# Hybrid decoder block on eight cores: the first two key tiles from small pieces, five key tiles ahead of c and u, and 20 gather buffers

**Profiler page.** The page is one execution under the profiler, slowest core; times in us unless marked ns, Lnnn a source line. Parts: engine busy times, 40 slices in busy tenths (PEclk is TensorE's granted clock), DMA queues, the critical chain, the costliest instruction groups (busy, mean ns, idle before and its releaser), DMA issues.

```text
span 416.9 us, 3565 instructions; the slowest of 8 cores (411.3 to 416.9 us)
## 1 busy us (share of the span) xinstructions
PE 280.4 (67%) x1288; PEld 131.4 (32%) x1288; DVE 192.1 (46%) x475; ACT 92.0 (22%) x168; POOL 62.4 (15%) x70
## 2 busy tenths in 40 slices
PE   0799999999998999998715443506256543345563
PEld 0587245575233777334413111102011111011110
DVE  0625664524376000204941979478435444434544
ACT  2575813423045312002003011011000000000002
POOL 0000000000000000000450150603433212333200
PEclk9988889989899999999968595956876666686689
DMA  6999999995999999959599999999999999999991
GB/s 100 356 314 318 345 332 342 350 310 206 287 335 345 340 344 347 342 168 303 207 287 341 366 287 331 336 337 339 335 339 341 329 340 336 336 334 331 348 321 50
DMA packets 19602, 128.79 MB, mean 309 GB/s; under 512 B 2304, under 2 KB 2304, under 8 KB 5120
## 3 DMA queue, kind: packets, MB, share of 16 engines
q0 software_dynamic: 9504, 67.11, 47.8%
q1 hardware_dynamic: 9936, 61.44, 44.7%
q10 hardware_dynamic: 144, 0.00, 0.0%
HBM read 128.29 MB, written 0.26 MB: 308 GB/s over the span
## 4 chain that ended last, share of the span: by engine, by line
PE 48%; DMA 28%; DVE 11%; issue 8%; ACT 3%; POOL 1%; DVEq 0%; SPq 0%; POOLq 0%; ACTq 0%
DMA uv<-in_experts,expert 22%; PE bank L924 12%; PE bank L945 6%; PE bank L1191 6%; PE bank L946 6%; PE bank L947 6%; PE bank L1159 4%; DMA uv<-in_experts,last_rows 4%; DMA xT_raw<-in_x_turned 3%; DVE junk_d L877 2%; PE bank L940 2%; PE bank L1091 2%; PE bank L998 1%; DVE spread L888 1%; PE bank L952 1%
## 5 line engine op out<-in xcount | busy, mean ns | idle before, releaser
L1191 PE MATMUL bank<-uv,spread 128*64 128x512 f32 x256 | 84.6, 819 | 100.8 <-DVE spread L888 100.8
L877 DVE CUSTOM_DVE_ANT_0 junk_d<-uv,bank 128x1024 bf16<-128x1024 f32 x64 | 78.1, 1221 | 77.1 <-DMA uv<-in_experts,expert 73.9
L396 POOL DMA_INDIRECT uv<-in_experts,expert x62 | 58.5, 943 | 324.9 <-DVE expert L819 201.5
L1191 PEld LDWEIGHTS bank<-uv,spread 128*64 128x64 f32 x256 | 22.7, 188 | 162.0 <-DVE spread L888 117.9
L924 PE MATMUL bank<-ring,xT_own 128*64 128x512 f32 x192 | 47.5, 644 | 0.0
L587 ACT ACTIVATE hid<-dots,rs 128x4 f32<-128x4 f32 (+2 forms) x20 | 5.9, 296 | 156.2 <-DVE dots L877 156.2
L945 PE MATMUL bank<-xT_hi,kw_hi 128*128 128x512 f32 x64 | 27.7, 433 | 13.9 <-DVE xT_lo L635 13.5
L946 PE MATMUL bank<-xT_lo,kw_hi 128*128 128x512 f32 x64 | 26.9, 420 | 0.0
L947 PE MATMUL bank<-xT_hi,kw_lo 128*128 128x512 f32 x64 | 26.9, 420 | 0.0
L422 ACT ACTIVATE k_rot<-bank 32x512 f32<-32x512 f32 x32 | 18.9, 589 | 26.9 <-PE bank L947 21.9
L924 PEld LDWEIGHTS bank<-ring,xT_own 128*64 128x64 f32 x192 | 13.6, 144 | 28.7 <-issue 28.6
(11 more groups left out here) (183 smaller groups left out, 298.8 us busy)
## 6 DMA issues: line engine op xcount, KB each, us to landing
ring<-in_weights SPq DMA_DIRECT2D x47, 1024.0 KB, 13.0
late<-in_weights SPq DMA_DIRECT2D x4, 1024.0 KB, 22.3
xT_raw<-in_x_turned SPq DMA_DIRECT2D x4, 512.0 KB, 11.7
x_sb<-in_x_tok SPq DMA_DIRECT2D x4, 512.0 KB, 15.9
ring<-in_weights SPq DMA_DIRECT2D x2, 512.0 KB, 9.7
uv<-in_experts,expert POOLq DMA_INDIRECT x62, 19.4
rope_sb<-in_rope_k SPq DMA_DIRECT2D x1, 512.0 KB, 18.8
rows_sb<-in_rows SPq DMA_DIRECT2D x1, 512.0 KB, 13.4
```

Source lines behind the costliest of these rows:

```text
L396: pool.indirect_dma_start(out=dst, out_offset=None, in_=table, in_offset=bass.IndirectOffsetOnAxis(ap=rows, axis=0)).then_inc(landed, 16)
L877: v.tensor_tensor_reduce(junk_d[:], uv[:, s % GSLOTS, 0:D], xd, 1.0, 0.0, ALU.mult, ALU.add, accum_out=dots[:, s:s + 1]).then_inc(dot_done, 1)
L1191: last = pe.matmul(bank[half * OWN:(half + 1) * OWN, 1], w, uv[:, s % GSLOTS, D + half * HALF:D + (half + 1) * HALF], start=False, stop=s ...
```

**Old kernel.**

| what | value |
|---|---|
| three runs | 417.15, 416.3, 413.33 us; median 416.3 |
| the profiled execution | 418.77 us; its slowest core has a span of 416.9 us |
| spans of the eight cores | 411.3 to 416.9 us |
| mean granted TensorE clock | 0.817 to 0.839 |
| busy in the span: TensorE, VectorE, ScalarE, GpSimd | 280.4, 192.1, 92.0, 62.4 us |
| bytes by DMA | 128.79 MB: 61.44 MB by the hardware queue, 67.11 MB by the gathers |
| mean rate over the span | 309 GB/s |
| first matmul | 13.54 us |
| first gather issued, last dot product | 201.9 us, 407.7 us |

**Task.**

```python
xn = rms_norm(h, norm1_g)                                  # x: (1, 512, 1024) float32
cb, cc, cu, q, k, v, g_conv, g_attn = split(xn @ w_in)     # eight parts of 1024 columns
y_conv = (cb * causal_dwconv3(cc * cu)) @ w_out_conv
q, k = rotary(q), rotary(k)                                # 16 half heads of 64
y_attn = diff_attention(q, k, v) @ w_out_attn              # causal, softmax_1 - lam * softmax_2
h = h + (sigmoid(g_conv) * y_conv + sigmoid(g_attn) * y_attn) @ w_o
# PEER: 8 heads, each picks 16 of 16384 experts by product keys
xn = rms_norm(h, norm2_g)
s1, s2 = split_query(xn @ w_q) @ keys1.T, ... @ keys2.T    # 128 keys each
experts, gates = top16_of_sums(top16(s1), top16(s2))
act = gelu(einsum('td,thkd->thk', xn, u_tab[experts])) * gates
h = h + einsum('thk,thkd->td', act, v_tab[experts])
out = rms_norm(h, final_norm_g)
```

**Modification.** The first MB of key weights is stored in four pieces of 256 KB, which hold two features blocks (c) of both tiles each, and is started by the queue of ScalarE, while that of SyncE starts with x, in two pieces of 256 KB and three of 512 KB. Tiles 0 and 1 are computed together, c by c. The splits of tiles 2 and 3 go into the memory of x_hi, which is not yet in use. Third chunk of k is loaded ahead of c and u, and tile 4 is computed ahead of them; the row factors come later in tile 3. Seven more gather buffers are places of the ring, each taken once the routing weights in it are used; the buffers uv themselves go from 11 to 13. Banks of PSUM move accordingly.

```diff
-LOADS = chunks("k", [0, 1]) + [(n, i) for i in range(3) for n in "cu"] + chunks("k", [2]) + [("c", 3), ("u", 3)]
-LOADS += chunks("b") + chunks("k", [3]) + chunks("q") + chunks("gc") + chunks("ga")
+LOADS = chunks("k", [0, 1, 2]) + [(n, i) for i in range(CHUNKS) for n in "cu"]
+LOADS += chunks("k", [3]) + chunks("b") + chunks("q") + chunks("gc") + chunks("ga")
...
-KEY_TILE_BANKS = (0, 1, 2, 3, 0, 1, 0, 1)
-X_PARTS = 4
+KEY_TILE_BANKS = (0, 1, 2, 3, 5, 1, 2, 3)
+HALO_BANK = 0
+X_PARTS = (range(0, 1), range(1, 2), range(2, 4), range(4, 6), range(6, 8))
+K_PARTS = 4
+K_PART = CHUNK // K_PARTS
-GSLOTS = 11
+UV_SLOTS = 13
+GSLOTS = UV_SLOTS + RING
...
+        RING_ORDER = [RINGED.index((f"p{u}", part)) % RING for u in range(UNITS) for part in range(CHUNKS // 2)][1:]
+        def uv_slot(s):
+            n = s % GSLOTS
+            return uv[:, n] if n < UV_SLOTS else ring[:, RING_ORDER[n - UV_SLOTS]]
...
+        def key_tile(t):
+            if t in (2, 3):
+                return x_hi[:, 2 * (t - 2)], x_hi[:, 2 * (t - 2) + 1]
+            return kw_hi[:, t % 2], kw_lo[:, t % 2]
...
-            sp.dma_start(k_raw(0), weights[0][:, 0:K_TILE]).then_inc(chunk_sem("k", 0), 16)
-            for k in range(X_PARTS):
-                feats = slice(k * DC // X_PARTS, (k + 1) * DC // X_PARTS)
-                sp.dma_start(xT_raw[:, feats], x_turned[:, feats]).then_inc(xT_in[k], 16)
-            sp.dma_start(k_raw(1), weights[0][:, K_TILE:CHUNK]).then_inc(k0_in, 16)
+            for k, feats in enumerate(X_PARTS):
+                src = x_first[k].unsqueeze(1) if k < 2 else x_rest[k - 2]
+                sp.dma_start(xT_raw[:, feats.start:feats.stop], src).then_inc(xT_in[k], 16)
             for name, part in LOADS[1:]:
...
                     sp.dma_start(const_sb[:], consts).then_inc(const_in, 16)
+                if (name, part) == ("k", 2):
                     sp.dma_start(rope_sb[:], rope_k).then_inc(rope_in, 16)
                     sp.dma_start(xT_own[:], x_turned_own).then_inc(x_own_in, 16)
...
+                if UV_SLOTS <= s < GSLOTS:
+                    pool.wait_ge(w_used, sec_done(f"p{(s - UV_SLOTS + 1) // 2}"))
                 if s >= GSLOTS:
                     pool.wait_ge(y_mm, s - GSLOTS + 1)
-                gather(uv[:, s % GSLOTS], experts, ...)
+                gather(uv_slot(s), experts, ...)
...
-            act.dma_start(param_sb[:, 0:DC], params[:, 0:DC]).then_inc(g1_in, 16)
+            for k in range(K_PARTS):
+                act.dma_start(k0_part(chunk_in("k", 0), k), k_first[k]).then_inc(k0_in[k], 16)
+                if k == 0:
+                    act.dma_start(param_sb[:, 0:DC], params[:, 0:DC]).then_inc(g1_in, 16)
...
             def split_hi(t):
-                act.wait_ge(*(landed("k", t // 2) if t != 1 else (k0_in, 16)))
-                if t >= 2:
-                    act.wait_ge(k_mm, t - 1)
-                copy(kw_hi[:, t % 2], k_raw(t)).then_inc(kw_hi_done, 1)
+                act.wait_ge(*(landed("k", t // 2) if t != 2 else (k1_in, 16)))
+                if t >= 4:
+                    act.wait_ge(k_mm, 2 if t < 6 else t - 1)
+                copy(key_tile(t)[0], k_raw(t)).then_inc(kw_hi_done, 1)
...
+            def first_keys():
+                w_hi, w_lo = (x[:].rearrange("p t n -> p (t n)").rearrange("p (c t n) -> p c t n", c=DC, t=2)
+                              for x in (kw_hi, kw_lo))
+                for c in range(DC):
+                    pe.wait_ge(k0_hi_done, c // 2 + 1)
+                    pe.wait_ge(xT_hi_done, c + 1)
+                    for t in range(2):
+                        pe.matmul(bank[:, KEY_TILE_BANKS[t]], w_hi[:, c, t], xT_hi[:, c], start=c == 0, stop=False)
+                    pe.wait_ge(k0_lo_done, c // 2 + 1)
+                    for t in range(2):
+                        pe.matmul(bank[:, KEY_TILE_BANKS[t]], w_lo[:, c, t], xT_hi[:, c], start=False, stop=False)
+                    pe.wait_ge(xT_lo_done, c + 1)
+                    for t in range(2):
+                        last = pe.matmul(bank[:, KEY_TILE_BANKS[t]], w_hi[:, c, t], xT_lo[:, c],
+                                         start=False, stop=c == DC - 1)
+                last.then_inc(k_mm, 2)
...
-                    if between and c == DC // 2:
+                    if between and c == DC - 2:
                         between()
...
-            keys(0)
-            keys(1)
+            first_keys()
             keys(2)
             keys(3, row_factors)
+            keys(4)
             pe.wait_ge(own_ready, 1)
             for part in range(CHUNKS):
                 project_part("c", part, 4, own_x)
                 project_part("u", part, 6, own_x)
+                if part == 0:
+                    pe.wait_ge(k_ready, 1)
                 project_halo(part)
-                if part == 2:
-                    keys(4)
             keys(5)
```

More of the change, by code:

```diff
@@ L122, in after, with decoder_block @@
         self.eng.wait_ge(self.sem, self.k)
-def decoder_block(nc, x_tok, x_turned, x_turned_own, x_own, weights, consts, params, rows, rope_k, mask, experts, out):
+def decoder_block(nc, x_tok, x_first, x_rest, x_turned_own, x_own, k_first, weights, consts, params, rows, rope_k, mask, experts, out):
     ctx = ExitStack()
@@ L257, in decoder_block @@
         o_sb = sb("o_sb", [P, HALF])
-        uv = sb("uv", [P, GSLOTS, 2 * D])
+        uv = sb("uv", [P, UV_SLOTS, 2 * D])
         bank = ctx.enter_context(nc.psum_tensor("bank", [P, 8, 512], F32))
@@ L266, in decoder_block @@
         x_in = [sem(f"x_landed{b}") for b in range(TB)]
-        g1_in, k0_in = sem("g1_landed"), sem("k0_second_tile_landed")
-        x_own_in, xT_in = sem("x_own_landed"), [sem(f"xT_landed{k}") for k in range(X_PARTS)]
+        g1_in, k0_in = sem("g1_landed"), [sem(f"k0_landed{k}") for k in range(K_PARTS)]
+        k1_in = sem("k1_first_tile_landed")
+        x_own_in, xT_in = sem("x_own_landed"), [sem(f"xT_landed{k}") for k in range(len(X_PARTS))]
         w_in = [sem(f"w_landed{s}") for s in range(RING)]
@@ L273, in decoder_block @@
         eps_set, n1_sq, n1_std, n1_rs = sem("eps_set"), sem("n1_squares"), sem("n1_std"), sem("n1_rsqrt")
+        k0_hi_done, k0_lo_done = sem("k0_hi_done"), sem("k0_lo_done")
         xT_hi_done, xT_lo_done = sem("xT_hi_done"), sem("xT_lo_done")
@@ L333, in landed, with k0_part @@
         def landed(name, part):
-            return chunk_sem(name, part), 16 if name == LATE else 16 * (RINGED.index((name, part)) // RING + 1)
+            if name == LATE:
+                return chunk_sem(name, part), 16
+            at = RINGED.index((name, part))
+            return chunk_sem(name, part), 16 * (at // RING + (1 if at % RING else 0))
         def released(name, part):
             if name == "k":
-                return kw_lo_done, 2 * part + 2
+                return (kw_lo_done, 2 * part) if part else (k0_lo_done, K_PARTS)
             return w_used, USES.index((name, part)) + 1
+        def k0_part(buf, k):
+            return buf[:, k * K_PART:(k + 1) * K_PART]
+        def key_tile(t):
+            if t in (2, 3):
+                return x_hi[:, 2 * (t - 2)], x_hi[:, 2 * (t - 2) + 1]
+            return kw_hi[:, t % 2], kw_lo[:, t % 2]
         def k_raw(t):
@@ L364, in load @@
                     sp.wait_ge(*released(*RINGED[RINGED.index((name, part)) - RING]))
-                sp.dma_start(chunk_in(name, part), weights[LOADS.index((name, part))]).then_inc(chunk_sem(name, part), 16)
-            sp.dma_start(k_raw(0), weights[0][:, 0:K_TILE]).then_inc(chunk_sem("k", 0), 16)
-            for k in range(X_PARTS):
-                feats = slice(k * DC // X_PARTS, (k + 1) * DC // X_PARTS)
-                sp.dma_start(xT_raw[:, feats], x_turned[:, feats]).then_inc(xT_in[k], 16)
-            sp.dma_start(k_raw(1), weights[0][:, K_TILE:CHUNK]).then_inc(k0_in, 16)
-            for name, part in LOADS[1:]:
-                load(name, part)
+                sp.dma_start(chunk_in(name, part), weights[LOADS.index((name, part)) - 1]).then_inc(chunk_sem(name, part), 16)
+            for k, feats in enumerate(X_PARTS):
+                src = x_first[k].unsqueeze(1) if k < 2 else x_rest[k - 2]
+                sp.dma_start(xT_raw[:, feats.start:feats.stop], src).then_inc(xT_in[k], 16)
+            for name, part in LOADS[1:]:
+                if (name, part) == ("k", 1):
+                    sp.dma_start(k_raw(2), weights[0][:, 0:K_TILE]).then_inc(k1_in, 16)
+                    sp.dma_start(k_raw(3), weights[0][:, K_TILE:CHUNK]).then_inc(chunk_sem("k", 1), 16)
+                else:
+                    load(name, part)
                 if (name, part) == ("k", 1):
@@ L404, in _ @@
                     pool.wait_ge(expert_ready, s // TOPK + 2)
+                if UV_SLOTS <= s < GSLOTS:
+                    pool.wait_ge(w_used, sec_done(f"p{(s - UV_SLOTS + 1) // 2}"))
                 if s >= GSLOTS:
                     pool.wait_ge(y_mm, s - GSLOTS + 1)
```

(83 more changed lines are left out.)

7 lines of the change are left out of this document (removed).

**Outcome.** New time over old: 0.9878, so faster.

| | before | after | ratio, 95% interval |
|---|---|---|---|
| first chip (A), 6 and 6 runs | 416.46 us (413.33 to 417.15) | 410.79 us (409.87 to 412.04) | 0.9878 [0.9847, 0.9910] |
| a later chip (C), 13 and 4 runs | 413.11 us | 407.14 us | 0.9866 [0.9844, 0.9889] |
| profiled executions, chip A | 418.77 us, slowest core 416.9 | 410.45 us, slowest core 408.7 | |

The change gains 5.7 us on chip A and 6.0 us on chip C. On chip B, which ran the first four experiments, most executions (all six of the kernel with the old order) had two or more cores at a lower clock for the whole run, so for that chip the text gives means over the single cores whose mean granted clock was above 0.838, with their number.

A forecast was written before the change was run, and what follows sets the result against it. TensorE was taken to bound the kernel up to the routing near 200 us, then the gathers' bytes to 407.7 us. 416.3 - 4 (early start) - 2 (buffers) gave about 410 us, range 406 to 415.

The forecast's parts named there:

- the early start: Front of the kernel: fewer bytes ahead of the first matmul, smaller pieces; 4 us kept of the total.
- the order of the loads: Loads and key tiles at the front: no matmul is removed, so no gain was counted.
- the 2 us of the buffers: Gathers, after routing: 20 buffers keep more requests waiting; half of 0.8 and 3.2 us, counted as 2 us.
- Its main rival: Front and gathers: c and u wait behind the third key chunk, deeper queues collide; 418 us; no chance of its own.
- the first matmul 3.7 us earlier: Start of the kernel: 256 KB each of x and k needed, first matmul from 13.54 to near 9.8 us.
- the lead travels down: From the start onward: the 4 us gain can carry on, with about 4.4 us of DMA slack at 90 to 110 us.
- the queue of loads waits on TensorE rather than the reverse: Front, up to the routing near 200 us: TensorE sets the pace with hardly a gap, so the 4 us gain can carry.
- the refill near 240 us: Gathers, 14 us after the 11 buffers are first full: 322 GB/s raised to 341 would save 0.8 us, half counted.
- the long stretch: Gathers, the 157.5 us behind the refill: 334 GB/s raised to 341 would save 3.2 us, half counted.

The follow-up runs named there:

- the first four experiments: 20 gather buffers alone on the kernel before: 406.26 us per core; the kernel after with 11 buffers: 404.42, with old load order: 406.09, with old start: 404.17.

**Why the prediction was right, and where its sum was not.**

The prediction said 410 us, within 406 to 415; the change takes the kernel from 416.46 to 410.79 us (ratio 0.9878). The direction and the total were right. That the total was so close is in part luck: the 4 us that it gave to the early start came mostly from the order of the loads, which it counted as nothing; the 2 us of the buffers were 1.3 or less; and 1.4 us came, on one chip, from the slowest core, which the sum did not have. Its main rival pointed at the part that turned out to gain most.

**Main cause.** TensorE had caught up with its weights between 37 and 72 us. In the kernel before with only the buffers changed, the DMA engines were busy 1.00 of that stretch, at 338 GB/s in the mean of eight cores, and from its first matmul to the end of key tile 5 TensorE waited 2.1 us: 1.5 for key tile 4, whose chunk landed amid those of c and u and was then still to be split, and 0.6 for c and u. With the third key chunk and key tile 4 ahead of c and u, and the start still as it was, these waits were 0.2 us. So the order of loads and tiles gave most of what the front gained. With the start put back to the old one and the new order kept, a core took 404.2 us on average, against 406.3 us with neither (both with 20 gather buffers): 2.1 us. With the order put back and the new start kept it took 406.1 us: 0.2 us. With both, the new front and 11 buffers gave 404.4 us against 407.6 us for the kernel before: 3.2 us. Each of these differences has a standard error of about 0.5 us. The order took with it where the tile is split and the loads of the rope table and the own x; which of these counts was not tried by itself.

**The early start.** The prediction had the first matmul 3.7 us earlier, at 9.8 us on the slowest core, since half as many bytes lie in front of it, and carried 4 us of it to the end. The start came 3.5 to 3.8 us earlier on average (11.2 to 7.6 us in one pair of traces, 11.7 to 7.9 in the other), and at 8.84 us on the slowest core. In the mean the size of that step was right; its reason was so in part. The split of x began 2.6 us earlier, held at the end by the 4 KB of the gain and not by x, and 0.9 us came from a first matmul that no longer waits for the low part of x. That the lead travels down was wrong: of 3.5 to 4.0 us, 1.2 or 1.3 were left behind key tile 5, with the old order as with the new one, and most of the rest went into waits for c and u. The step that failed is the reading that the queue of loads waits on TensorE rather than the reverse. It waits for free places over the whole kernel, but in the stretch up to 90 us, where the prediction itself called the DMA engines saturated, TensorE waits on what they bring. The trace that was read hid it: its TensorE was held at 0.84 to 0.92 of the clock from 37 to 72 us and waited 0.2 us up to tile 5, where the same front waited 1.3 us (clock 0.98 to 1.00) and 2.1 us (clock 1.00) in its two other traces.

**The order.** The prediction counted nothing for it, since no matmul is removed, and named it as the danger: the third key chunk ahead of c and u would make them wait. The new order did not: the waits for c and u went from 0.6 to 0.1 us with the old start and from 2.4 to 1.7 with the new one, and the wait of 1.5 us for key tile 4 is gone. It is the early start that makes them wait. From the first matmul to the end of tile 5 it is 60.8 us with the old order and start, and 58.6 us with the new order and the old start.

**The buffers.** Counted at 2 us, half of 0.8 for the refill near 240 us and half of 3.2 for the long stretch. Put into the kernel before by themselves, they brought the mean core from 407.6 to 406.3 us: 1.3 us. All of it is the refill: the rate between 230 and 250 us went from 315 to 338 GB/s, worth 1.4 us. The term for the long stretch was nothing: 338 GB/s from 250 to 385 us with 11 buffers and with 20, and on the two other chips 2 or 3 GB/s less with 20. There the time from the first gather to the end fell by 0.6 us and by nothing, so 1.3 us is near the upper end. An observed rate of 334 under a best of 341 was taken as room, and it was not.

**What was left out.** The time is that of the slowest core. Small first pieces made the eight cores start closer together: the first matmul had lain between 9.6 and 13.3 us and lies between 6.7 and 8.6 us; with the start alone put back it lay between 10.2 and 13.5. The slowest core was 3.5 us above the mean and is 2.1 us above it. That makes 6.0 us out of 4.6 on that chip; on the first chip the slowest core was 3.0 us above the mean after the change, and no such gain can be shown. In one execution each the slowest core was 3.0 us above the mean with the old start and the new order, and 2.0 with the new start as well: too few to show that the closer start is what narrows the end.

**The clock.** In the first pair of traces the kernel before had a granted clock of 0.87 to 0.90 from 15 to 110 us and the kernel after 1.00, and the first gather was 8.6 us earlier. With 1.00 after and 0.98 to 1.00 before it was 3.1 us earlier, and the ratio of the times was the same (0.9866). Why that one execution was held lower, and how often others of the kernel before on that chip were, stays open, as they have no trace.

**What to carry to other kernels.**

Where loads and matmuls are near balance, an earlier start is worth only what the next stage's data lets through, here 1.2 of 3.5 us: look at what the engine waits for there, and load first what still has to be prepared before it can be used. More buffers pay where a queue runs empty, here once for 20 us, and not where the rate with fewer buffers is already the same. A trace with a low clock can hide waits for data: the slower engine needs it later. Compare the granted clock of the same window in both traces, on every core, before a difference of milestones is put down to the code.

**What the runs showed of the hardware.**

**A third level of the clock.** Inside the kernel before, amid unbroken key matmuls, the granted clock fell to 0.81. Core 6, window of 4 us, and the matmuls took 0.43 us where they had taken 0.39:

```profile
24.00:28.00 4.00, 4.00 (x17) 3.33 (x16) 0.17 (x1) 2.01 (x4) 0.00 (x0) 0.81 0.93 287
```

0.81 is neither of the two usual levels, 1.2 and 2.4 GHz. The Trainium skill, page "TensorE: Matmul & The Clock Gate", section "Seeing it yourself", tells of a limit on peak current that takes a whole die to 13/16 of the clock, 81.2%, when several of its cores run dense matmuls. The level agrees with the 0.81 of the row. It did not stay: on this core the clock was 0.81 four times in the first 120 us, each time for 15.1 us, and 1.00 between. Nor does the whole die always go together here: in the kernel after with the old order of loads, cores 0 and 1 had a mean of 0.83 from 15 to 110 us and cores 2 and 3 of the same die 1.00. Core 0 and then core 2:

```profile
15.00:110.00 95.00, 95.00 (x403) 52.76 (x403) 43.06 (x68) 41.63 (x63) 0.00 (x0) 0.83 0.91 300
```

```profile
15.00:110.00 95.00, 90.35 (x449) 47.60 (x447) 47.09 (x82) 44.00 (x69) 0.00 (x0) 1.00 0.98 328
```

**Two issuing queues move no more bytes.** In the first 15 us the eight cores moved 179 to 270 GB/s before, mean 229, and 224 to 235 GB/s after, mean 229 (chip C; the means on chip A are 220 and 225). Not a higher rate but the order and the size of the pieces, and the first matmul's one wait less, made the start earlier, and the cores came out more alike. The Trainium skill, page "DMA: Bandwidth & Descriptors", section "Issuing engines are not separate DMA queues", says that DMAs started by different engines run on the same 16 DMA engines and that a second starter saves only the time of starting them; the nearly equal means agree.

**A deeper queue of gathers waits longer.** The median from issue to landing, on the slowest cores of chip C, with 11 buffers and then with 20:

```profile
uv<-in_experts,expert POOLq DMA_INDIRECT x62, 19.5
```

```profile
uv<-in_experts,expert POOLq DMA_INDIRECT x41, 45.3
```

The time to land more than doubles, while the mean rate from 250 to 385 us is 339 GB/s with 11 buffers and 337 with 20.
